# A hybrid convolution and latent-attention layer on eight cores: squares of the core's own tokens summed by TensorE, the head's loads in landing order, ScalarE's side work one unit later, spills later and in parts

### What is the reference?

```
mod = c @ w_ada + b_ada;  shift, scale, gate = split(mod, 3)
h = rms_norm(x, g_pre) * (1 + scale) + shift
a_v, a_b, a_c, a_z, q_lat, kv_lat, k_rope, b_z, gate_a, gate_b = split(h @ w_in)
y_a = (a_b * causal_dwconv3(a_c * a_v) * silu(a_z)) @ w_conv_out
q   = rms_norm(q_lat, g_q) @ w_uq;   kv = rms_norm(kv_lat, g_kv) @ w_ukv      # rotary on parts
y_b = (causal_softmax_attention(q, kv) * silu(b_z)) @ w_mla_out
out = x + gate * rms_norm((sigmoid(gate_a) * y_a + sigmoid(gate_b) * y_b) @ w_out, g_post)
```

### Which lines change?

- The two `own` loads and their squares are gone. ScalarE squares all 288 columns of `h_f`, one of the 8 planes at a time; `oss` moves from behind `kv` 9 to behind `kv` 7 and sums the squares by 24 matmuls of one column; `orb` moves from behind `kv` 11 to behind `kv` 9. One tile `xt` 13 more is in the head's list of loads, and `ada` and `xt` tiles alternate.
- ScalarE does the extra work of a unit behind the next unit's splits; root, newton and gain stand one unit later in the plan.
- The spill of `m_a` and `zgate` stands three tiles later; that of `gate_b` is two parts, behind `uq` 3 and `uk` 1.

```diff
@@ -89,8 +89,8 @@
 
 KEY_LOADS = [("ada", 0), ("kw", 0), ("xt", 0), ("ada", 1), ("xt", 1), ("ada", 2), ("xt", 2), ("ada", 3), ("xt", 3), ("kw", 1),
              ("ada", 4), ("xt", 4), ("ada", 5), ("xt", 5), ("ada", 6), ("ada", 7), ("xt", 6), ("xt", 7), ("xt", 8), ("xo", 0),
-             ("own", 0), ("own", 1), ("ada", 8), ("ada", 9), ("xt", 9), ("ada", 10), ("ada", 11), ("xt", 10), ("ada", 12),
-             ("ada", 13), ("xt", 11), ("ada", 14), ("ada", 15), ("xt", 12)]
+             ("ada", 8), ("ada", 9), ("xt", 9), ("ada", 10), ("ada", 11), ("xt", 10), ("ada", 12), ("xt", 11), ("ada", 13),
+             ("xt", 12), ("ada", 14), ("xt", 13), ("ada", 15)]
 
 KEY_PRODUCTS = []
 for _m in range(EARLY):
@@ -119,11 +119,9 @@
 def _plan():
     for b in range(SB):
         _unit("kv", b, ("xt", b))
-        if b == 8:
-            TILES.extend([("own", 0), ("own", 1)])
+        if b == 7:
+            _unit("oss", 0)
         if b == 9:
-            _unit("oss", 0)
-        if b == 11:
             _unit("orb", 0)
     w1 = 0
     for j in range(KQ):
@@ -157,22 +155,22 @@
                     for b in range(SB * (j - 1) // 7, SB * j // 7):
                         _extra("level", b)
             if kind == "zz":
-                if j == 0:
+                if j == 1:
                     _extra("mean", 0)
-                if j == 1:
                     _extra("root", 0)
-                if j == 2:
+                if j == 3:
                     _extra("newton", 0)
-                if j >= 2:
-                    for b in range(SB // 4 * 3 * (j - 2) // 6, SB // 4 * 3 * (j - 1) // 6):
+                if j >= 3:
+                    for b in (2 * (j - 3), 2 * (j - 3) + 1):
                         _extra("gain", b)
                 if j % 2:
                     _unit("qr", (j // 2 % 2, j // 4), ("qr", j // 4))
                 if j in (4, 6):
                     _unit("qrt", (j // 2 - 2, 0))
             if kind == "gb":
-                if j < 4:
-                    _extra("gain", SB - 4 + j)
+                if j < 5:
+                    for b in ((10, 11), (12,), (13,), (14,), (15,))[j]:
+                        _extra("gain", b)
                 if j in (0, 1):
                     _unit("qrt", (j, 1))
                 if j in (1, 3, 5):
@@ -200,8 +198,8 @@
 
 _plan()
 FIRST = len([u for u in UNITS if u[0] in ("kv", "oss", "orb")])
-SPILL_Z = ("w1", KQ + 7 * KD + 2)
-SPILL_B = ("uk", 0)
+SPILL_Z = ("w1", KQ + 7 * KD + 5)
+SPILL_B = {("uq", 3): range(0, 6), ("uk", 1): range(6, KD)}
 W_FINAL = len(W_TILES)
 for _j in range(KD):
     TILES.append(("gate", _j))
@@ -224,7 +222,7 @@
 _held = {}
 _turn = [0] * DEEP
 for _s, _t in enumerate(TILES):
-    _p = (_s - DEEP_FROM) % DEEP if DEEP_FROM <= _s < DEEP_TO else _s % RAW
+    _p = (_s - DEEP_FROM + 1) % DEEP if DEEP_FROM <= _s < DEEP_TO else _s % RAW
     RAW_PLACE.append(_p)
     RAW_BEFORE.append(_held.get(_p))
     RAW_TURN.append(_turn[_p])
@@ -380,7 +378,6 @@
         R += 16
         w_hi = at("w_hi", R, [RING, 1024], F32R)
         w_lo = at("w_lo", R + 12, [RING, 1024], F32R)
-        sq_sum = at("sq_sum", R + 24, [P])
         r_o = at("r_o", R + 24.5, [3, len(EXT_AT)])
         r_diag = at("r_diag", R + 25, [len(EXT_AT), P])
         q_lat = at("q_lat", R + 24, [KQ, OWN])
@@ -448,8 +445,7 @@
         x_slot(6, R)
         ada_raw = [at(f"ada_raw{n}", R + 8 + 4 * n, [D]) for n in range(ADA_RAW)]
         h_f = at("h_f", R + 24, [KD, EXT])
-        squares = at("squares", R + 33, [KD, P])
-        junk_o = at("junk_o", R + 37, [1024])
+        squares = at("squares", R + 33, [KD, EXT])
         kw_raw = at("kw_raw", R + 64, [KD * KVW])
         c_row = at("c_row", R + 74, [D])
         kv_part = at("kv_part", R + 78, [KVW])
@@ -521,8 +517,6 @@
         kw_low = sem("kw_low")
         kwr_step = sem("kwr_step")
         own_sq = sem("own_sq")
-        halo_sq = sem("halo_sq")
-        halo_sum = sem("halo_sum")
         ro_step = sem("ro_step")
         ro_root = sem("ro_root")
         shift_done = sem("shift_done")
@@ -713,14 +707,12 @@
                         sp.wait_ge(gate_done, before[1] + 1)
                     elif before[0] == "stat":
                         sp.wait_ge(stat_done, before[1] + 1)
-                    elif before[0] == "own":
-                        sp.wait_ge(own_sq, before[1] + 1)
                     else:
                         sp.wait_ge(wlo, W_AT[before] + 1)
                 n = {"gate": 2 * KD + i}.get(kind, i)
                 sp.dma_start(raw_tile(s)[:, 0:tile_width(t)], source[kind][n]).then_inc(raw_in[RAW_PLACE[s]], 16)
 
-            source = {"gate": wada, "stat": xall, "own": xtok, "w1": w1, "xt": xt, "uq": uq, "qr": qr,
+            source = {"gate": wada, "stat": xall, "w1": w1, "xt": xt, "uq": uq, "qr": qr,
                       "uk": uk, "uv": uv, "mo": mo, "wo": wo}
 
             sp.dma_start(c_row[0:1, :], crow).then_inc(crow_in, 16)
@@ -734,8 +726,7 @@
                     sp.dma_start(h_f[:], xo).then_inc(xo_in, 16)
                 else:
                     load(TILE_AT[t])
-            sp.wait_ge(own_sq, TB)
-            sp.wait_ge(halo_sum, 1)
+            sp.wait_ge(p_full, unit("oss", 0) + 1)
             sp.dma_start(half_mask[:], hmask.to_broadcast([P, HALO])).then_inc(pos_in, 16)
             sp.dma_start(pos_i[:], pos).then_inc(pos_in, 16)
             sp.dma_start(inv_f[:], invf.to_broadcast([P, HALF])).then_inc(pos_in, 16)
@@ -751,10 +742,11 @@
                         wait_free(sp, unit("zz", j))
                     sp.dma_start(m_a_d.ap(), m_a[:]).then_inc(ma_out, 16)
                     sp.dma_start(zgate_d.ap(), zgate[:]).then_inc(zg_out, 16)
-                if t == SPILL_B:
-                    for j in range(KD):
+                if t in SPILL_B:
+                    for j in SPILL_B[t]:
                         wait_free(sp, unit("gb", j))
-                    sp.dma_start(gate_b_d.ap(), gate_b[:]).then_inc(gb_out, 16)
+                    part = slice(SPILL_B[t].start, SPILL_B[t].stop)
+                    sp.dma_start(gate_b_d.ap()[:, part, :], gate_b[:, part, :]).then_inc(gb_out, 16)
                 if t == ("gate", 0):
 
                     for n in range(N_UNITS - 8, N_UNITS):
@@ -771,7 +763,7 @@
                     sp.wait_ge(ma_out, 16)
                     sp.dma_start(m_a2[:], m_a_d.ap()).then_inc(ma_in, 16)
                     sp.wait_ge(t_full, P_LAST[len(A_UNITS) - 2] + 1)
-                    sp.wait_ge(gb_out, 16)
+                    sp.wait_ge(gb_out, 32)
                     sp.dma_start(gate_b2[:], gate_b_d.ap()).then_inc(gb_in, 16)
                 if t == ("wo", 1):
 
@@ -920,11 +912,6 @@
                     if i >= 1:
                         act.wait_ge(stat_done, i)
                     act.activation(junk_a[:], x, ACT.Square, accum_out=x_ss[:, i:i + 1]).then_inc(stat_done, 1)
-                elif kind == "own":
-                    x = tile_in(act, t)
-                    if i >= 1:
-                        act.wait_ge(own_sq, i)
-                    act.activation(junk_o[:], x, ACT.Square, accum_out=o_ss[:, i, 0:1]).then_inc(own_sq, 1)
                 elif t in W_AT:
                     j = W_AT[t]
                     x = tile_in(act, t)
@@ -959,24 +946,25 @@
             for k in range(EARLY, KD):
                 key_high(k)
             prepare(("xt", EARLY))
+            def own_squares(k):
+                act.wait_ge(xo_in, 16)
+                act.activation(squares[:, k, :], h_f[:, k, :], ACT.Square).then_inc(own_sq, 1)
+
             for b in range(SB):
                 take_latents(b)
-                if b + SLOTS < SB:
-                    prepare(("xt", b + SLOTS))
+                if b < 2 or 5 <= b < 12:
+                    prepare(("xt", {0: 7, 1: 8}.get(b, b + 4)))
                 if b in (2, 3):
-                    prepare(("own", b - 2))
-                if b == 3:
-                    act.wait_ge(xo_in, 16)
-                    act.wait_ge(own_sq, TB)
-                    act.activation(squares[:], h_f[:, :, EXT - P:EXT], ACT.Square).then_inc(halo_sq, 1)
-                if b == 6:
-                    act.wait_ge(ro_step, 2)
+                    for k in range(4 * (b - 2), 4 * (b - 1)):
+                        own_squares(k)
+                if b == 7:
+                    act.wait_ge(ro_step, 1)
                     act.activation(r_o[:, 1, :], r_o[:, 0, :], ACT.Sqrt).then_inc(ro_root, 1)
-                if b in (11, 13, 14):
-                    prepare(W_TILES[SB + {11: 0, 13: 1, 14: 2}[b]])
-                if b >= SB - 4:
-                    for k in (2 * (b - SB + 4), 2 * (b - SB + 4) + 1):
+                if b >= SB - 5 and b < SB - 1:
+                    for k in (2 * (b - SB + 5), 2 * (b - SB + 5) + 1):
                         h_high(k)
+                if b >= SB - 3:
+                    prepare(W_TILES[SB + b - SB + 3])
 
             def y_high(i):
                 act.wait_ge(y_ready, i + 1)
@@ -1009,6 +997,8 @@
```

(50 more changed lines are left out.)

### Where does the old version spend its time?

How to read it: one execution, slowest core, us unless ns; L and a number is a source line. 1 busy time by engine, 2 the same in 40 slices (tenths; PEclk the granted TensorE clock), 3 DMA queues, 4 the chain that set the end, 5 groups by cost and what they waited for, 6 DMA issues and landing times.

```text
span 582.1 us, 9224 instructions; the slowest of 8 cores (562.4 to 582.1 us)
## 1 busy us (share of the span) xinstructions
PE 508.0 (87%) x3496; PEld 479.9 (82%) x3496; DVE 364.6 (63%) x694; ACT 276.1 (47%) x544; POOL 75.6 (13%) x101
## 2 busy tenths in 40 slices
PE   2798639999999999997776699689999999979995
PEld 0697639999999999997776699677988889879974
DVE  2861628567976657576666596665467553478674
ACT  2344143545655558454653275643434233474452
POOL 1760000233233000049000300000000000000000
PEclk9999767888888888999999989999999999989999
DMA  8997443786587775173432754220023202145641
GB/s 228 338 318 230 147 154 108 218 265 214 192 275 233 232 220 180 59 240 104 149 121 73 251 173 154 88 96 1 1 74 109 72 2 108 61 156 148 218 145 73
DMA packets 25373, 90.59 MB, mean 156 GB/s; under 512 B 3313, under 2 KB 3697, under 8 KB 24434
## 3 DMA queue, kind: packets, MB, share of 16 engines
q1 hardware_dynamic: 25330, 90.01, 47.8%
HBM read 85.80 MB, written 4.19 MB: 155 GB/s over the span
## 4 chain that ended last, share of the span: by engine, by line
PE 59%; DVE 13%; DMA 11%; ACT 7%; issue 7%; SPq 2%; POOL 1%; DVEq 0%; ACTq 0%; POOLq 0%
PE psum L1624 18%; PE psum L1625 17%; PE psum L1626 17%; DMA raw<-in_xt 5%; DVE w_lo L788 3%; PE psum L1758 2%; DMA ada_raw<-in_wada 2%; DMA raw<-in_w 2%; ACT w_hi L932 2%; ACT f_hi L932 2%; PE psum L1742 1%; PE psum L1744 1%; DVE f_lo L788 1%; DVE lat L1318 1%; DMA raw<-in_uk 1%
## 5 line engine op out<-in xcount | busy, mean ns | idle before, releaser
L1624 PE MATMUL psum<-h_lo,w_hi 128*128 128x256 f32 (+1 forms) x472 | 143.3, 304 | 15.2 <-DVE w_lo L788 15.2
L1625 PE MATMUL psum<-h_hi,w_lo 128*128 128x256 f32 (+1 forms) x472 | 142.0, 301 | 0.0
L1626 PE MATMUL psum<-h_hi,w_hi 128*128 128x256 f32 (+1 forms) x472 | 141.8, 300 | 0.0
L1624 PEld LDWEIGHTS psum<-h_lo,w_hi 128*128 128x128 f32 x472 | 99.0, 210 | 16.8 <-issue 16.6
L788 DVE TENSOR_TENSOR w_lo<-raw,w_hi 128x1024 fp32r<-128x1024 f32 (+1 forms) x59 | 71.0, 1204 | 53.1 <-ACT w_hi L932 52.9
L1625 PEld LDWEIGHTS psum<-h_hi,w_lo 128*128 128x128 f32 x472 | 98.9, 209 | 0.1
L1626 PEld LDWEIGHTS psum<-h_hi,w_hi 128*128 128x128 f32 x472 | 98.5, 209 | 0.0
L932 ACT ACTIVATE w_hi<-raw 128x1024 fp32r<-128x1024 f32 (+1 forms) x59 | 61.1, 1036 | 63.3 <-PE psum L1626 21.3
L1478 DVE TENSOR_REDUCE row_max<-psum 128x1 f32<-128x512 f32 (+3 forms) x40 | 24.4, 611 | 43.4 <-PE psum L1744 28.6
L1102 ACT ACTIVATE pt_hi<-psum 128x512 fp32r<-128x512 f32 (+3 forms) x38 | 21.0, 554 | 52.2 <-PE psum L1758 52.2
L1624 PE MATMUL psum<-kn_lo,pt_hi 128*128 128x256 f32 x136 | 41.3, 304 | 1.8 <-DVE pt_lo L788 1.0
(11 more groups left out here) (268 smaller groups left out, 1256.0 us busy)
## 6 DMA issues: line engine op xcount, KB each, us to landing
raw<-in_w SPq DMA_DIRECT2D x45, 512.0 KB, 4.9
raw_b<-in_w SPq DMA_DIRECT2D x22, 512.0 KB, 5.6
ada_raw<-in_wada SPq DMA_DIRECT2D x16, 512.0 KB, 9.1
raw<-in_xt SPq DMA_DIRECT2D x16, 512.0 KB, 10.1
raw<-in_xall SPq DMA_DIRECT2D x10, 512.0 KB, 4.8
raw<-in_wada SPq DMA_DIRECT2D x8, 512.0 KB, 5.3
raw<-in_mo SPq DMA_DIRECT2D x8, 512.0 KB, 3.9
raw<-in_wo SPq DMA_DIRECT2D x8, 512.0 KB, 4.2
```

The source lines that it names most:

```text
L1624: pe.matmul(out_, a[0], b[1], start=start, stop=False)
L1625: pe.matmul(out_, a[1], b[0], start=False, stop=False)
L1626: return pe.matmul(out_, a[0], b[0], start=False, stop=stop)
```

### How fast was the old version?

| | before |
|---|---|
| time, median of 3 | 587.0 us (586.88 to 587.47) |
| profiled execution's own time | 583.68 us |
| its span, slowest core | 582.1 us (cores 562.4 to 582.1) |
| mean granted TensorE clock, by core | 0.920 to 0.969 |
| PE busy | 508.0 us (87%) |
| DVE busy | 364.6 us (63%) |
| ACT busy | 276.1 us (47%) |
| bytes moved | 90.59 MB, mean 156 GB/s |

### What was expected?

The prediction took TensorE's waits for splits, not TensorE itself, to bound the two changed stretches: 12 us from the head plus 12 us from 270 to 360 us, 24 us, less 3 us, giving 566 us; 8 in 10 between 555 and 578.

### Did it help?

The kernel now needs 8.1% less time.

The kernel after takes 539.66 us (median of 10 runs) beside 586.97 us before: the ratio is 0.919, with an interval of 0.918 to 0.921. The forecast was 566 us.

A forecast was written before the change was run, and what follows sets the result against it.

The forecast's parts named there:

- the head: The kernel's opening stretch, its chain running through loads: about 12 us gained by ending TensorE's waits, net of added matmuls.
- side work: From 270 us, ScalarE stands 8.8 us before the latents' squares, ahead of the next high part; turning this round gains 7 us.
- the first spill: From 270 to 360 us, a weight load behind it in SyncE's order costs TensorE 5.3 us; 5 us counted as gained.
- the second spill: The spill of the second gate, now issued in parts: worth nothing or 1 us.
- 15 us of waits: In the opening stretch, TensorE waits 8.5 us for the diagonal and 7.6 us for splits; 15 of 16.1 us go.
- 4 us for TensorE's clock: In the opening stretch, TensorE no longer runs at the half clock that the gaps brought: 4 us gained.
- the new one-column sums: 24 one-column float32 matmuls on TensorE's path in the opening stretch; 23 more than before cost about 7 us.
- The way to a slower kernel: Sum unit behind the eighth key unit waits for late own-token squares, and a lower clock takes later gains: 589 us; slower 0.05.
- What was taken off for giving back: 3 us lost: VectorE, busy 63% of the span, limits next in both stretches, and always-busy TensorE gets less than full clock.

### Why the direction was right and the size wrong

**What the change did.** It took waits for late inputs out of TensorE's way in four stretches, and that is the main cause of the gain: the waits for low parts of weights alone fell from 28.3 us to 7.1 us, and the 8.5 us for the diagonal of roots that scales the core's own tokens went. On a chip where the cores kept their full clock the kernel before took 574.8 us and the kernel after 538.8 us, a ratio of 0.9365. By stages, on cores at equal clocks, 15.1 us came from the head, 9.5 us from ScalarE's side work moved behind the next unit's splits, 5.9 us from the stage of the first spill and 4.6 us from that of the second. With only the head's part the kernel took 561.5 us and with only the rest 556.5 us; with the side work put back its stage went from 70.7 to 80.0 us; with both spills put back their two stages went from 42.0 to 56.1 us, and these two were never undone singly. The forecast was 21 us saved; 36 us are the change's on equal clocks, and 47 us were measured. That TensorE would gain by waits taken away was right; each of the savings was taken too small, the second spill's most of all, and a loss was taken off that did not come.

**The head: the waits right, the sum 3 us short.** The forecast counted 15 us of waits as gone, 4 us for TensorE's clock, less 7 us for the new one-column sums, 12 us in all. On one core 16.8 us of idle time went; the sums took 5.7 us there (7.8 us on another core), and busy time grew by only 1.8 us, so by that sum some 3.9 us came back from the clock, whose mean in the stretch rose from 0.82 to 0.92: 15.0 us. Each term was off by 2 us at most. The waits that the forecast named went with the change: VectorE no longer stands before a reduction, and ScalarE no longer idles 11.58 us for a token tile. The way to a slower kernel that it named, TensorE waiting at the sums for late squares, did not come about: TensorE had no idle time ahead of them. What the missing reduction, the smaller load and the new order of loads are each worth was not tried.

**The side work: term too small.** The forecast gave 7 us to turning round ScalarE's order; measured were 9.5 us, and 9.3 us with that order and the plan undone. The waits were taken from 270 us on, while the squares of the latents begin at 256 us: over the whole stage ScalarE stood 16.7 us before the squares, and 5.6 us after. That explains the miss only in part, since 13.6 us of TensorE's 15.5 us of waits in the stage were in view; the forecast gave no working for taking 7 us of them. They fell to 7.1 us on most cores, and TensorE's busy time fell by some 2 us more. The Trainium skill ("TensorE: Matmul & The Clock Gate", the section "Architectural detail: the array is 16× 32×32, not 1× 128×128") says that ScalarE and VectorE take their queues strictly in order. The trace agrees for ScalarE: its splits stood behind the waiting squares, and with the side work behind the next split and its later steps planned a unit later the stage fell from 80 to 71 us.

**The first spill: about right.** The forecast gave it 5 us, the TensorE wait of one late split. Its stage, from the first to the last gate, gained 5.9 us, and lost 7.7 us where both spills were put back.

**The second spill: the step that was wrong.** The forecast said that issuing it in parts is worth nothing or 1 us, and named no row for that. The stage behind it gained 4.6 us, and lost 6.4 us when both spills were undone. What stands in the chain is the load behind the spill, not the spill: SyncE issued the second `uk` tile only once the last gate was done and the spill sent (345.79 and 346.17 us), the tile took 5.9 us to land, and ScalarE, in order, held the q parts behind its split. Undone, the chain runs gate, spill, 8.32 us of DMA, split, low part of q. After, both `uk` tiles are issued before the last part of the spill; that the later place does this, and not the cut in two, is read from this order and was not tried. The page before had this DMA in its chain (1% of the span, about 6 us), and it was not followed up.

**What was taken off for giving back: nothing came.** The forecast took off 3 us, since VectorE would be the next limit and TensorE be granted less than the full clock wherever it is always busy. From the first exponential of attention to the end, before and after take 207.8 and 207.4 us, and the convolution units 122.4 and 122.3 us on cores at equal clock. The lower clock was read off the slowest core alone: six cores of the same execution were as busy there at 1.00.

**The clock: 12 us that no run shows to be the change's.** The profile before was read on its slowest core, and that core ran at a granted clock of 0.81 from 90 to 230 us, between 1.2 and 2.4 GHz. That took 134.4 us for units that took 122.4 us on six other cores of the same execution; the kernel before measured 587.0 us there and 574.8 us on a chip where, in the three profiles taken beside it, no core ran so, which is the same 12 us. Seven of twelve executions of after in the first comparison had no such core. On another chip, where both kernels had such cores, they took 586.4 and 555.8 us, 31 us apart. The forecast never looked at the other cores' windows, so it took the slow core's level as given for both kernels. Even without these 12 us the gain of 36 us would have been well above the 21 us forecast. The idea that the head's gaps are what brings this clock about does not hold: with the gaps gone, four cores ran at 0.81 in a profile of the head's part alone and six in one of the whole change (552 us at that clock, 535 us on its two other cores), and with the gaps left in, no core of another profile did. Whether the change makes that clock rarer on a given chip stays open: in the first comparison all ten timed runs of before took 584.75 us or more, while seven of twelve executions of after were at 538 to 540 us, and no run tells why.

The Trainium skill ("TensorE: Matmul & The Clock Gate", Part 1) states a peak-current limit that takes a whole die to 13/16 of the clock once three of its cores run dense matmuls, and holds it while the load lasts. The level agrees, 13/16 is 0.81. "Whole die" does not agree in every run: in the profile before cores 2 and 3 had it and cores 0 and 1 did not. On one chip all eight cores did the same dense work at 1.00, in the profiles of three kernels.

### What carries over to other kernels?

On an engine that issues in order, look for what stands behind a waiting instruction, not at the instruction: a spill, a reduction or a square that waits can hold the load or the split that the next stage needs, and the fix is to issue it a few places later. Read such a stage from its beginning to its end before sizing it, and follow every DMA in the chain to the instruction that held its issue. Before forecasting from the slowest core, compare its granted clock with the other cores', since 12 us of this kernel's time came and went with it; and read a level of the clock as a rule only if the other cores show it too.

### What had not been expected of the hardware

- The granted clock can fall in a stretch in which TensorE is recorded as busy. With the engine at full clock and fully busy before, it went from 1.00 to 0.50 on all eight cores during the 24 one-column sums or at their end (51.34 to 59.2 us on core 2), and came back only after wide matmuls had resumed:

```profile
52.00:54.00 2.00, 2.00 (x20) 2.00 (x19) 0.00 (x0) 0.70 (x2) 0.00 (x0) 0.99 1.05 305
54.00:56.00 2.00, 2.00 (x11) 2.00 (x11) 0.00 (x0) 0.40 (x1) 0.00 (x0) 0.50 0.97 293
...
62.00:64.00 2.00, 2.00 (x10) 2.00 (x9) 1.97 (x5) 0.00 (x0) 0.00 (x0) 0.50 0.14 27
64.00:66.00 2.00, 2.00 (x15) 2.00 (x14) 0.63 (x1) 0.83 (x3) 0.00 (x0) 0.95 0.79 241
```

  On core 2 some 10 us, from 54 us on, went at 1.2 GHz, the latter half of them wide matmuls; on the other cores it was less, 3 us at least. Another form of the sum was not tried.
- The 0.81 clock can hold for a pair of cores (2 and 3) while their neighbours (0 and 1) with the same work stay at 1.00. It differs from run to run and from chip to chip: all eight cores, six, four, two and none were seen.
